# A step's transposes moved ahead of its ticks in the joined stage of a hybrid decoder layer

**Profile.** How to read it: one execution, slowest core, us unless ns; L and a number is a source line. 1 busy time by engine, 2 the same in 40 slices (tenths; PEclk the granted TensorE clock), 3 DMA queues, 4 the chain that set the end, 5 groups by cost and what they waited for, 6 DMA issues and landing times. The chain is left out here.

```text
span 2410.0 us, 39113 instructions
## 1 busy us (share of the span) xinstructions
PE 2296.3 (95%) x14855; PEld 2112.7 (88%) x14855; DVE 1318.1 (55%) x2384; ACT 791.6 (33%) x1527; POOL 757.7 (31%) x537
## 2 busy tenths in 40 slices
PE   7998898999999989989988799999999999999999
PEld 7998648999899878888877476999999999999999
DVE  6467113636437577566455111773666666666666
ACT  5223022243244464464354000532432222232222
POOL 2212201122212111011000130234576666666665
PEclk9999598999999999999999899999999999999999
DMA  4322707226624121112243342632111111111112
GB/s 166 129 103 100 228 5 213 81 78 226 127 61 138 45 89 57 36 57 84 69 132 72 125 126 90 238 141 98 59 38 47 52 53 54 53 53 46 52 45 106
DMA packets 137354, 226.97 MB, mean 94 GB/s; under 512 B 30842, under 2 KB 95226, under 8 KB 136572
## 3 DMA queue, kind: packets, MB, share of 16 engines
q1 hardware_dynamic: 120188, 192.55, 26.1%
q0 software_dynamic: 4992, 20.22, 2.4%
q10 hardware_dynamic: 12000, 11.80, 1.7%
HBM read 176.80 MB, written 55.08 MB: 96 GB/s over the span
## 5 line engine op out<-in xcount | busy, mean ns | idle before, releaser
L1087 POOL TENSOR_TENSOR next_w_lo<-next_raw,next_w_hi 128x1024 fp32r<-128x1024 f32 x38 | 94.7, 2493 | 521.1 <-ACT next_w_hi L1227 521.1
L1232 ACT ACTIVATE att_pr<-att_S,att_nmx 128x63 f32<-128x63 f32 (+8 forms) x192 | 109.8, 572 | 392.9 <-DVE att_nmx L1415 392.6
L1195 PE MATMUL att_facc<-h_hi,next_w_hi 128*128 128x344 f32 x624 | 210.5, 337 | 8.9 <-DVE att_zf L1396 6.9
L1195 PE MATMUL att_facc<-h_lo,next_w_hi 128*128 128x344 f32 x624 | 202.8, 325 | 0.0
L1195 PE MATMUL att_facc<-h_hi,next_w_lo 128*128 128x344 f32 x624 | 202.7, 325 | 0.0
L2606 POOL TENSOR_TENSOR up_w_lo<-up_raw,up_w_hi 128x512 fp32r<-128x512 f32 x112 | 159.2, 1434 | 35.7 <-ACT up_w_hi L2456 34.6
L2992 DVE TENSOR_TENSOR up_z<-tl_bank,up_z 128x688 f32<-128x688 f32 x176 | 153.9, 874 | 24.5 <-PE tl_bank L2845 4.8
L1195 PEld LDWEIGHTS att_facc<-h_hi,next_w_hi 128*128 128x128 f32 x624 | 120.8, 194 | 10.6 <-DVE att_zf L1396 5.9
L2793 PE MATMUL tl_bank<-up_x_hi,up_w_lo 128*128 128x258 f32 x640 | 129.0, 283 | 0.0
L2793 PE MATMUL tl_bank<-up_x_lo,up_w_hi 128*128 128x258 f32 x640 | 128.9, 283 | 0.0
L1244 ACT ACTIVATE att_ptr<-att_tp 63x128 f32<-63x128 f32 (+4 forms) x256 | 98.0, 409 | 93.9 <-PE att_tp L1158 93.6
(11 more groups left out here) (457 smaller groups left out, 6309.8 us busy)
## 6 DMA issues: line engine op xcount, KB each, us to landing
up_raw<-in_w_ff SPq DMA_DIRECT2D x66, 512.0 KB, 3.6
z<-att_zf SPq DMA_DIRECT2D x120, 172.0 KB, 4.2
next_raw<-in_w_in SPq DMA_DIRECT2D x40, 512.0 KB, 4.2
tl_tmp<-z SPq DMA_DIRECT2D x24, 516.0 KB, 5.7
fr_raw<-in_w_in SPq DMA_DIRECT2D x14, 512.0 KB, 5.3
zn<-fr_x SPq DMA_DIRECT2D x10, 516.0 KB, 2.9
fr_x<-in_xT SPq DMA_DIRECT2D x8, 644.0 KB, 9.4
up_raw<-in_w_up ACTq DMA_DIRECT2D x10, 512.0 KB, 4.0
```

Source lines behind the costliest of these rows:

```text
L1087: pool.tensor_tensor(w_lo[:, u % 2], raw[:, u % 2], w_hi[:, u % 2].bitcast(F32), ALU.subtract).then_inc(f_lo, 1)
L1195: mm = pe.matmul(sum_place(g), w[:, u % 2, k, :], h[:, k, c * CW:(c + 1) * CW], start=(x == 0), stop=(x == 23))
L1232: act.activation(pr[:, J % 2, 0:n], S[J % 2][:, 0:n], ACT.Exp, bias=nmx[:, J % 2:J % 2 + 1], accum_out=rs[:, J % 2:J % 2 + 1]).then_inc(s_ ...
```

**Starting point.**

| What | Value |
|---|---|
| Median of 3 runs | 2406.37 us (2404.48 to 2410.33) |
| Profiled execution: time, span | 2411.62 us, 2410.0 us |
| TensorE matmuls busy | 2296.3 us, 95% of the span |
| VectorE busy | 1318.1 us, 55% |
| ScalarE busy | 791.6 us, 33% |
| Granted TensorE clock, mean | 0.969 |
| TensorE busy, 404 to 800 us | 394.06 of 396 us, clock 1.00 |
| TensorE busy, 800 to 1200 us | 374.47 of 400 us, clock 0.97, 0.97, 0.93, 0.93 in the four hundreds |

**Reference program.**

```python
z = rmsnorm(x, p['norm_mix']) @ p['w_in']           # 1024 tokens, 54 units of 128 columns
...
# attention of one block of 128 queries, for each head
lc = q . kc * scale + bias    # compressed keys, 63 of them
ls = q . ks * scale + bias    # selected blocks (all up to the query, at this length)
lw = q . kw * scale + bias    # window of 512 keys
oc, osel, ow = softmax(lc) @ vc, softmax(ls) @ vs, softmax(lw) @ vw
o = g[..., 0:1] * oc + g[..., 1:2] * osel + g[..., 2:3] * ow
...
# recurrence, along the tokens
r = sigmoid(xc @ w_lru_a + b_lru_a); i = sigmoid(xc @ w_lru_i + b_lru_i)
a = exp(-C * r * softplus(-lam)); h[t] = a[t] * h[t - 1] + sqrt(1 - a[t]**2) * (i * xc)[t]
```

**Change tried.** In the list of TensorE, the transposes of step J, and the transposes of finished outputs ("turn"), move from the end of the step to right behind the scores of step J + 1. The ticks of step J, the gate products and the values of step J - 1 follow them. The lists of the other engines, the buffers and the waits are as before.

```diff
             for J in range(NST):
                 if J + 1 < NST:
                     scores(J + 1)
+                transposes(J)
+                if J % NJ == 8:
+                    turn(J // NJ, 0)
+                if J % NJ == 2 and J >= NJ:
+                    turn(J // NJ - 1, 1)
                 for tick in ticks[J]:
                     filler(tick)
                 if J + 1 in gate_at:
                     gate_products(J + 1)
                 if J >= 1:
                     values(J - 1)
-                transposes(J)
-                if J % NJ == 8:
-                    turn(J // NJ, 0)
-                if J % NJ == 2 and J >= NJ:
-                    turn(J // NJ - 1, 1)
             values(NST - 1)
```

**After the run.** Slower: a run takes 7.7% more time than it did.

The kernel became slower: 2593.85 us in the median (2588.94 to 2597.04) against 2408.14 us before, a ratio of 1.0771 with a 95% interval of 1.0746 to 1.0797. The profiled execution has a span of 2594.0 us, 184 us more than the 2410.0 us of before.

A forecast was written before the change was run, and what follows sets the result against it. TensorE was taken to set the joined stage's time. Some 80 us of pauses in the first 72 steps and about 53 us in the later 120 made 133 us; forecast 2535 us, range 2455 to 2610.

The forecast's parts named there:

- The rival: Joined stage: transposes that run early free ScalarE's copies, the values' waits go, about 2380 us; chance of faster 0.07.
- The pause of 1.4 us in 54 steps: First 72 steps: TensorE stands still awaiting exponentials, 54 steps at about 1.4 us and 18 at 0.3 us, 80 us.
- steps with the narrow compressed keys: Among the first 72 steps: those with narrow compressed keys wait less before the transposes, about 0.9 us.
- Gates cover the wait: First 72 steps: gate products cover the wait for exponentials in some 18 steps, leaving 0.3 us each.
- Two microseconds on each group of three late steps: Later 120 steps: 2 us on each of 40 groups, 80 us, less 27 us of waits that go, about 53.
- the 2.17 us wait of the values: A late step: values wait for copies behind an exponential; claimed not to vanish, since that exponential is wanted a tick earlier.
- the early step: Step used to size the early pause: last tick ends near 603.8, exponentials come about 2.3 us after the ticks.

**Why the prediction was right, and what it mis-sized.**

**The main cause.** A step's ticks are matmuls of the input projection that do not depend on its attention. In the old order they lie between the newest scores and the transposes, and cover the time in which VectorE evicts the last chunk (the finished sums of four ticks) and takes the maxima and ScalarE takes the exponentials. In the new order the transposes, with all ticks queued behind them, wait for that chain, and the chain cannot start before the previous ticks end, because VectorE evicts their chunk before it takes the maxima. That closes a loop: the first 72 steps, each of which ends a chunk, take 6.7 us a step, where they took 5.1 us. It is shown by the kernel with the changed order in which VectorE takes the maxima before the eviction: 2462.92 us instead of 2593.85, while the same edit in the old order brought only about 5 us.

**Direction and mechanism.** The forecast was 2535 us (2455 to 2610), slower, by that chain. Right: the kernel took 2593.85 us, in the range but 59 us over the forecast. The rival, that early transposes free the copies and the waits of values vanish, was half right: those waits, 21.9 us before, do vanish, yet the transposes wait 149 us in their place.

**The pause of 1.4 us in 54 steps.** The prediction put 1.4 us of standstill on each early step without gate products (small matmuls for the recurrence) and 0.3 us on the 18 with them, 80 us in all. This was well sized: cut step by step, TensorE stood still for 73 us in the 54 steps, 1.35 us each, and for 2.5 us in the 18, and its standstill over the first 72 steps grew from 0.5 to 76 us. It was partly luck. The prediction had put steps with the narrow compressed keys at 0.9 us and then counted them at 1.4 us like the others; in the middle of the stretch the waits were 1.6 us for selected, 1.4 us for window and 0.8 us for compressed keys, and a few waits of up to 3.4 us for VectorE's masking of the first query block, which it did not have, made up for the narrow ones.

**The term that was missing: the same work took longer.** The sum held pauses alone. But TensorE was also busy 43.5 us longer in the first 72 steps and 19.5 us longer in the others, with the same work. These 63 us, which the sum had at nothing, are more than the whole of the 59 us by which the forecast fell short. So a step away from gate products lost 2.1 us and not 1.4 (4.68 to 6.76 us in the mean, from its row maxima to the next). About 23 to 25 of the 43.5 us are the clock: the granted clock of the stretch fell from 1.00 to 0.93, since 16 of the 54 steps (one before the change) ran in part at the lower clock of 1.2 GHz and were busy 1.53 us longer each than those at full clock. The prediction named the clock only as a reason for a wide range, and gave it no term. When matmuls that nobody reads filled the pause, the clock rose to 0.99 and the kernel came to 2570.95 us, about 20 us faster with more work in it. The Trainium skill, page "TensorE: Matmul & The Clock Gate", section "What's actually happening", says that the array's clock is gated between 1.2 and 2.4 GHz by how busy TensorE has been of late; this case's trace agrees, 0.93 with the pauses and 0.99 with them filled. The remaining 20 us or so lie mostly in steps at full clock, and their cause stays open.

**Gates cover the wait.** The prediction held that gate products hide the pause. Right: steps with gate products went from 6.37 to 6.68 us in the mean, 0.3 us as forecast, and their transposes waited only 2.0 us in all. Gate products follow the ticks and are no part of the loop, so they fill TensorE's time while the chain runs.

**Two microseconds on each group of three late steps.** The prediction set 80 us there, less 27 us for waits that go, so 53; the late 120 steps lost 64 us. The pauses were again well sized: the transposes waited 71 us in all, and the standstill grew by 44.5 us, from 27 to 72. The rest, 19.5 us, is longer busy time, with a granted clock of 0.94 instead of 0.96. One detail was wrong: the prediction said that the 2.17 us wait of the values, seen in one late step, would not vanish, since the same exponential is wanted earlier. In that step it did vanish. The wait came back mainly in steps after a finished chunk (60.5 of the 71 us, in 35 steps), by the eviction; with the maxima ahead of the eviction 43 of the 64 us returned.

**Small slips of the working.** The terms add up to 133 us, which with the 2406 us of before is 2539 us and not 2535. The last tick of the early step ends at 603.92 by its row, not near 603.8; the pause of 1.4 us was taken from other times and does not hang on it.

**Which half of the change.** With the transposes moved ahead of the values alone the kernel took 2414.77 us, 0.3% over the time before; with them moved ahead of the ticks but kept behind the values it took 2687.01 us. The cost is in passing the ticks. Not settled: the 55 us that stay when the maxima go first. About 31 us of them lie in the first 72 steps, where 12.6 us of waits for VectorE's masking are left, and 21 us in the late ones; they were not taken apart by a run.

**What to carry to other kernels.**

Where an engine works through its list in order, independent work between a producer and its consumer is cover, and its place counts more than its amount: here the same ticks in another place cost 186 us. Before a consumer is moved ahead of it, follow the chain that the consumer waits for through the other engines' lists, and see whether that chain waits for the very work that is now behind it. If it does, the two form a loop, and the step takes the loop's whole length; another engine's order (here maxima before eviction) may be the cheapest place to cut it. Price short, regular pauses of TensorE at more than their own length: here a pause of 1.4 us cost a step 2.1 us, because the granted clock fell in some of the steps and the same matmuls took longer in the others.

**What the runs showed of the hardware.**

With pauses of 1.4 us in the mean ahead of the transposes in 54 of 72 steps, the granted clock over 486 us was 0.93, where it had been 1.00 without pauses. It was lowered in 16 of these 54 steps and stayed at 1.00 in the other 38; of two steps with the same work and the same standstill of 1.37 us, one had a clock of 0.78 and the other 1.00. With about 1 us of matmuls without use in 51 of the steps the clock of the stretch was 0.99, and the kernel took 2570.95 us instead of 2593.85 though it did more. After one pause of 1.80 us the ticks started 0.28 us apart instead of 0.16, at a granted clock of 0.50.
